# The pooling ring in the query weights' place, and attention's filling work split at block 10

**Trace summary.** One profiled execution on the slowest core, in us unless ns is written; L12 is line 12 of the kernel. 1 busy time (PEld: TensorE's weight loads), 2 busy tenths in 40 slices (PEclk: granted clock), 3 DMA queues, 4 the chain that ended last, 5 costly groups with the idle time before them and its releaser, 6 DMA issues.

```text
span 2131.7 us, 36864 instructions; the slowest of 8 cores (2104.1 to 2131.7 us)
## 1 busy us (share of the span) xinstructions
PE 1961.5 (92%) x13037; PEld 1064.9 (50%) x13168; DVE 1247.6 (59%) x1413; ACT 814.1 (38%) x1387; POOL 668.4 (31%) x439
## 2 busy tenths in 40 slices
PE   5999799787989999999999989899879899999997
PEld 3444455334545565565554445544454556565563
DVE  2366798878465344344534658899946644434355
ACT  3666555455231111111555655555533111111144
POOL 1155688667200000010004557777832000000000
PEclk9999999998999999999999989999979999999999
DMA  9244898996943033071222449899788123033012
GB/s 201 57 86 82 145 159 150 120 161 126 253 70 60 1 60 60 1 122 28 80 79 52 77 89 156 155 155 168 137 205 161 16 45 60 1 60 60 1 51 109
DMA packets 389265, 205.80 MB, mean 97 GB/s; under 512 B 300128, under 2 KB 366816, under 8 KB 389088
## 3 DMA queue, kind: packets, MB, share of 16 engines
q1 hardware_dynamic: 339696, 127.84, 29.2%
q0 software_dynamic: 49392, 75.60, 22.1%
HBM read 182.85 MB, written 23.10 MB: 97 GB/s over the span
## 4 chain that ended last, share of the span: by engine, by line
PE 76%; DVE 7%; issue 5%; DMA 4%; ACT 3%; SPq 2%; POOL 1%; DVEq 0%; ACTq 0%; POOLq 0%
PE psb L628 27%; PE psb L643 15%; PE psb L418 5%; PE psb L612 4%; PE psb L403 4%; DVE X L1011 4%; PE psb L526 4%; PE psb L547 3%; PE psb L496 3%; PE psb L469 3%; SPq L1305 2%; PE psb L533 2%; PE psb L556 2%; DMA MIX<-w_in 2%; PE psb L390 1%
## 5 line engine op out<-in xcount | busy, mean ns | idle before, releaser
L1011 DVE TENSOR_TENSOR_SCAN X<-X,psb 128x656 f32<-128x656 f32 (+16 forms) x264 | 619.0, 2374 | 129.2 <-ACT X L810 129.2
L628 PE MATMUL psb<-H,MIX 128*128 128x512 bf16 (+3 forms) x3476 | 621.2, 337 | 2.3
L628 PEld LDWEIGHTS psb<-H,MIX 128*128 128x128 bf16 x3520 | 344.4, 98 | 267.1 <-issue 0.2
L1174 POOL TENSOR_TENSOR X<-X 128x272 bf16<-128x272 f32 (+16 forms) x198 | 389.6, 1970 | 192.7 <-DVE X L1011 115.4
L872 ACT ACTIVATE FB<-psb 128x384 f32<-128x384 f32 (+3 forms) x220 | 112.3, 513 | 695.0 <-PE psb L628 670.5
L1052 DVE TENSOR_TENSOR MIX<-FB,psb 128x384 bf16<-128x384 f32 (+3 forms) x220 | 127.9, 582 | 415.6 <-PE psb L628 412.5
L643 PE MATMUL psb<-MIX 128*128 128x384 bf16 (+3 forms) x1748 | 316.6, 339 | 14.0 <-DVE MIX L1052 13.4
L810 ACT ACTIVATE X<-psb 128x800 f32<-128x800 f32 (+10 forms) x356 | 289.1, 833 | 86.5 <-PE psb L469 44.8
L1064 DVE TENSOR_TENSOR X<-X,psb 128x384 f32<-128x384 f32 (+3 forms) x480 | 273.3, 582 | 50.4 <-PE psb L643 32.1
L643 PEld LDWEIGHTS psb<-MIX 128*128 128x128 bf16 x1760 | 173.3, 99 | 150.0 <-issue 15.0
L1204 POOL DMA_DIRECT2D MIX<-w_ffn_in x24 | 21.2, 889 | 660.9 <-PE psb L643 624.4
(11 more groups left out here) (101 smaller groups left out, 1521.4 us busy)
## 6 DMA issues: line engine op xcount, KB each, us to landing
WB<-w_gates POOLq DMA_DIRECT2D x32, 768.0 KB, 7.6
MIX<-w_ffn_in POOLq DMA_DIRECT2D x20, 1024.0 KB, 11.8
MIX<-w_ffn_out POOLq DMA_DIRECT2D x10, 1024.0 KB, 17.3
X<-xT SPq DMA_DIRECT2D x4, 2048.0 KB, 32.7
X<-xT SPq DMA_DIRECT2D x4, 1536.0 KB, 22.2
MIX<-w_in POOLq DMA_DIRECT2D x4, 1024.0 KB, 31.0
WB<-w_out POOLq DMA_DIRECT2D x4, 1024.0 KB, 12.3
x_spill<-X SPq DMA_DIRECT2D x2, 2048.0 KB, 7.7
```

Of the source, the lines that this page charges most:

```text
L628: ins = e.matmul(PS(b[gu], 0, t1 - t0), lhsT=MIX[:, o_:o_ + 128], rhs=H(kc, t0, t1), start=kc == 0, stop=kc == 7)
L1011: e.tensor_tensor_scan(out=left, data0=left, data1=PS(7, 0, 1, 0, nq).to_broadcast([nq, n]), initial=1.0, op0=ALU.mult, op1=ALU.add).then_ ...
L1174: e.tensor_tensor(out=weights(u, hh, nq)[:, 0:n], in0=stick(u, nq)[:, hh, 0:n], in1=stick(u, nq)[:, hh, 1:n + 1], op=ALU.subtract).then_in ...
```

**Timings so far.**

| what | before |
|---|---|
| time, median of 3 runs | 2139.43 us (2131.77 to 2141.99) |
| span of the profiled execution, slowest core | 2131.7 us (cores: 2104.1 to 2131.7) |
| granted TensorE clock, die medians | 0.972, 0.969 |
| TensorE busy | 1961.5 us, 92% |
| VectorE busy | 1247.6 us, 59% |
| ScalarE busy | 814.1 us, 38% |
| GpSimd busy | 668.4 us, 31% |
| chain that ended last | TensorE 76%, VectorE 7%, issue 5%, DMA 4% |

**Computes.**

```python
def hybrid_layer(x, ...):
    h = rms_norm(x, norm1_g)
    proj = h @ w_in
    q, k, v, u, gate_pre = jnp.split(
        proj, [SB_WIDTH, 2 * SB_WIDTH, 3 * SB_WIDTH, 3 * SB_WIDTH + POOL_WIDTH], axis=-1)
    gates = jax.nn.sigmoid(gate_pre + b_gate)
    g_pool, g_sb = jnp.split(gates, N_BRANCHES, axis=-1)
    a = pool_mixer(u, pool_mix, pool_scale)          # trailing means over 2/4/8/16 tokens
    s = stick_breaking_attention(q, k, v)            # per 128-query block over its key prefix
    merged = g_pool * (a @ w_branch_pool) + g_sb * (s @ w_branch_sb)
    x = x + merged @ w_out
    h2 = rms_norm(x, norm2_g)
    gt, up = jnp.split(h2 @ w_ffn_in, 2, axis=-1)
    return x + (jax.nn.silu(gt) * up) @ w_ffn_out

# attention of one block, for each head:
    z = q @ k.T * scale                              # keys s < t only
    log_keep = where(mask, log_sigmoid(-z), 0)
    log_stick = cumsum(log_keep, reverse) - log_keep
    w = where(mask, exp(log_sigmoid(z) + log_stick), 0)
    out = w @ v
```

**Change tried.** u's ring moves from FB to the first half of WB, where the query weights lie. In the filling work the queries of tiles 3 and 4 come first instead of last, and all projections and pooling are spread over blocks 0 to 9 (before: blocks 0 to 7, and the queries of tiles 3 and 4 over the first eight steps of block 8). The merge is spread over blocks 10 to 16, from the seventh step of block 10 on (before: blocks 9 to 16, from the fifth step of block 9 on). The first two gate slabs wait for the last band, and block 8's transposes no longer do.

```diff
--- before.py
+++ after.py
@@ -123,6 +123,7 @@
 
 LAG = 3
 LEAST = 580
+MERGE = 10
 TAIL_BANKS = [0, 1, 2, 3, 5, 6]
 
 
@@ -179,7 +180,7 @@
             if i == 2 or self.l > 0:
                 early += [(1.73, ('v', kb, None)) for kb in tile_kbs(i)]
         for i in (3, 4):
-            early += [(1.73 * share(i), (kind, i, m)) for kind in ('k', 'q') for m in range(4)]
+            early += [(1.73 * share(i), (kind, i, m)) for kind in ('q', 'k') for m in range(4)]
         for i in (3, 4):
             early += [(1.73, ('v', kb, None)) for kb in tile_kbs(i)]
         early += [(1.73, ('u', kb, None)) for kb in tile_kbs(0)]
@@ -190,13 +191,11 @@
                     early.append(ahead[g])
                 early.append((0.5 * share(i), ('band', i, g)))
             early += ahead[3:]
-        queries = [f for f in early if f[1][0] == 'q' and f[1][1] > 2]
-        spread(of(0, 8), [f for f in early if f not in queries], LEAST)
-        spread(of(8, 9)[:8], queries)
+        spread(of(0, MERGE), early, LEAST)
         late = [((1.73 if (half, i) == ('gb', 4) else 2.6) * share(i), (half, n, i))
                 for tiles in ((0, 1, 2), (4, 3)) for n in range(8) for i in tiles
                 for half in ('ga', 'gb')]
-        spread(of(9, 17)[4:-9], late)
+        spread(of(MERGE, 17)[6:-9], late)
         return steps
 
     def unit_fills(self, u, head):
@@ -358,8 +357,8 @@
 
         def U(kb, c0, c1, nk):
 
-            o = kb % 8 // 2 * 2176 + 1024 + kb % 2 * 512
-            return FB[0:nk, o + c0:o + c1]
+            o = kb % 8 * 512
+            return WB[0:nk, o + c0:o + c1]
 
 
         @block.tensor
@@ -1124,11 +1123,8 @@
 
             def load_gate_slab(l, k):
                 off = k % 2 * GATE_N
-                if k == 0:
-                    pool.wait_ge(mm_done, ('q', l, 4, 3))
-                elif k == 1:
-                    pool.wait_ge(mm_done, ('u', l, 16))
-                    pool.wait_ge(mm_done, ('q', l, 4, 3))
+                if k < 2:
+                    pool.wait_ge(mm_done, ('band', l, 4, 3))
                 else:
                     n, i = PLANS[l].last_of_slab[k - 2]
                     pool.wait_ge(mm_done, ('gs' if i == 4 else 'bs', l, n, i))
@@ -1154,7 +1150,7 @@
                 pool.wait_ge(pool_done, ('blank', l))
 
                 plan = PLANS[l]
-                slabs = {plan.unit_of['q', 4, 3]: [0, 1]}
+                slabs = {plan.unit_of['band', 4, 3]: [0, 1]}
                 for k in range(2, 16):
                     n, i = plan.last_of_slab[k - 2]
                     slabs.setdefault(plan.unit_of['gb', n, i] - 2, []).append(k)
@@ -1293,9 +1289,6 @@
                         continue
                     if u >= 2:
                         sp.wait_ge(mm_done, ('av', l, u - 2))
-                    if kb == 8 and hp == 0:
-
-                        sp.wait_ge(mm_done, ('band', l, 4, 3))
                     for hh in range(2):
                         if hh == 1:
                             for kind, a, b in PLANS[l].unit_fills(u, 1):
```

**Predicted.** TensorE was taken to bound the stretch up to block 8, both engines nearly full beside the merge. Merge 15 to 18 us less, first stretch 8 more: 14 to 20 us gained in two layers, lower end counted, 2126 us (2104 to 2148).

**Outcome.** Run time went up by 1.1%.

The changed kernel takes 2165.01 us against 2139.88 us of the kernel before, median of 8 runs each; the ratio is 1.0108 (95% interval 1.0084 to 1.0132), so it is slower by 1.1%.

What follows compares the result with a forecast made beforehand.

Steps and rivals of the forecast that it cites:

- The projections' stretch: Up to block 8, TensorE sets the pace; taking block 9's matmuls adds some 8 us a layer, idle VectorE takes 20 us.
- The merge: Beside the merge both engines are nearly full; losing block 9's scans shortens it by 15 to 18 us a layer.
- the middle: Merge saving a layer taken between 22 us if VectorE bound it and 8 us if TensorE did: 15 to 18 us.
- the 20 us forecast: Block 9's eight scans of 1168 elements, at 2.2 ns an element, cost VectorE 20 us, which the merge loses.
- the lower bound: In the merge, losing block 9's attention saves 8 us a layer if TensorE bound it.
- its lower end: Of 14 to 20 us gained in two layers, as denser merge work meets the single branch bank and slab loads more often.
- The hole between the two stretches: Between projections and merge, TensorE busy 11.08 of 20 us; stays, as the merge again starts three units after the last band.
- The strongest way to the other side: Slab loads packed into seven blocks collide with transposes: a 19 us wait in the second layer too, about 2156 us.
- The ring's move and the order of the projections: Given no cost of their own: the change adds no work and spreads the queries over blocks 0 to 9.

**Why the prediction was wrong.**

The forecast was 2126 us, a gain of 14 us; the kernel takes 2165.01, a loss of 25 (ratio 1.0108, 1.0084 to 1.0132). **The main cause: TensorE sets most of the pace beside projections and merge alike, so taking block 9's attention out of the merge moves TensorE's work and saves little of it. And the merge's 80 halves (one is a gate's matmuls with its branch product), now in 24 units of attention instead of 29, make GpSimd stand in front of slab loads for 103 us, 53 before (both layers, mean of the cores). The adds that join two gated halves stand behind such a load in GpSimd's order, ScalarE's gates wait for the buffers that the adds free, and TensorE waits for ScalarE.** ScalarE's waits for adds rose from 1.7 to 10.2 us, and TensorE's waits for ScalarE's gates from 8.3 to 17.9 us, nearly all of the 10.2 us by which merge halves wait longer. These 10.2 us are a little more than half of the 18.1 us by which attention with its filling work grew on the mean core; the rest is 3.6 us of TensorE's busy time, 2.5 us of waits for transposes and slabs, and small waits.

In the changed kernel with slab loads of 64 columns, which hardly land late (1.7 us of waits), putting them one unit later in GpSimd's order brought ScalarE's waits for adds from 10.2 to 1.2 us, TensorE's for ScalarE from 18.1 to 9.7 us, and the median core of the profiled executions from 2125.0 to 2112.3 us (over all executions together from 2124.1 to 2115.6). With whole loads the same step only turned the waits into waits for slabs (23.8 us, ratio 1.0153). The kernel before was not run with that order; its ScalarE waits for adds for only 1.7 us in both layers, so by this chain it has little to gain.

- The projections' stretch would grow by some 8 us a layer, as TensorE binds it: right. It grew by 10.1 and 7.1 us, 5.6 and 6.5 of them TensorE's busy time, and the boundary behind it holds 2.3 us more of that in each layer. In the first layer TensorE also waits 3.1 us longer for transposes there; that fewer projections beside each early block leave those waits uncovered is argued from the traces and was not tried alone.
- **The merge would take 15 to 18 us less, the middle between 22 (VectorE binds) and 8 (TensorE binds): this step failed.** It took 3.9 and 1.0 us less. (The middle of 22 and 8 is 15; 15 to 18 lies above it.) VectorE was relieved of more than the 20 us forecast, from 225.5 to 200.7 us busy in a merge of some 253, and TensorE's busy time fell by 5.7 and 7.7, near the 8 of the lower bound. But TensorE's idle time was taken as fixed or falling, and its waits at merge halves rose by 6.3 and 3.9 us. The forecast gave denser merge work as a reason to count on its lower end, without a price, and GpSimd's order was no part of it. VectorE's share is real when nothing else changes: with 19.2 us of scans taken out of the kernel before, its merges shrank by 6.6 and 10.3 us. The change relieved VectorE and crowded the merge at once, and the crowding took the gain.
- The hole between the two stretches would stay: right, and it grew from 14.4 and 13.6 to 16.0 and 18.0 us. It now ends with a transpose that takes turns with two slab loads, up to 21.67 us on one core. Over attention with its filling work, transposes cost 13.6 us more and slabs 11.1 us less.
- The strongest way to the other side named 2156 us, by slab loads that collide with transposes (2139.88 and 19 us make 2159). The time was near, the mechanism mostly another: with the loads cut to 64 columns in both kernels, the changed one was still slower by 18.3 us in the median core, against 17.1 with whole loads. The slowest cores lie further apart than the median ones, by 27.3 us (2131.7 to 2159.0), and thin loads hardly change that either (2113.5 to 2138.7, 25.2 us).
- The ring's move and the order of the projections were taken as free. They are a small gain: with the split put back as it was and both kept, the kernel took 2132.93 us, ratio 0.9956 (0.9936 to 0.9977).

What stays open: with the split one block earlier, at block 9, the kernel took 2157.33 us (ratio 1.0083), with 22.8 and 16.4 us of waits for transposes and few more waits of merge halves. GpSimd stood longer at slab loads there too (44.1 and 38.2 us), with the merge in 28 units, but ScalarE waited for adds only 2.5 and 0.4 us. So its waits, and who pays for them, seem to depend on where in a unit a slab's last use falls as well as on how dense the merge is, and the two were not separated; nor was it measured how much of those transposes' delay is GpSimd's and how much traffic's. Of the first layer's loss with thin loads, 8.5 us remained after the loads were put one unit later (406.8 against 398.3 us from attention's first scores to the last branch product); its projections' stretch is 10.8 us longer.

**What to carry to other kernels.**

When two engines are both nine tenths busy, taking work from one gives back at most the other's idle time (here 19.2 us of scans gave back 6.6 and 10.3), and moving a boundary moves both engines' work. Before packing filling work denser, look for waits that stand in one engine's order ahead of work that others need, here a load's wait on GpSimd ahead of the adds that free buffers, and ask how they grow with the density. A load that waits for a buffer's last use belongs in the order where that wait is short, and needs enough use time in the other buffer to land.

**What the runs showed of the hardware.**

A small-packet transfer beside a large-packet one was slowed far more than its bytes suggest. With no slab load under way, transposes started up to 1136 packets of 256 bytes in a microsecond, and beside the slab loads about 25, one for each slab packet of 6 KB; where two slabs were loaded between projections and merge, a transpose of 3 to 4 us took up to 15.0 in the kernel before and up to 21.7 in the changed one. Yet thin loads bought only 0.9% in the kernel before (ratio 0.9913).

A GpSimd load that waits for its buffer holds the work behind it: after 9.57 us in front of one load, the add behind it started 0.02 us after the load's issue.
